# Reordering the last stage of a hybrid attention and DeltaNet block on eight cores: low parts ahead of the residuals, and half of the gate in two groups of 256 columns

## Chip, cores and metric

One Trainium2 chip, all 8 of its cores. Every core runs the same program on other data: each owns 128 of the 1024 tokens of the sequence. The metric is the device time of one execution in microseconds (us), that of the slowest core.

## What is computed

One encoder block with float32 inputs and outputs. What matters here is its end, after the two mixers and their merge:

```python
x = x + merged @ w_out[i]
h = rmsnorm(x, g_ffn[i])
gu = h @ w_gate_up[i]
x = x + (jax.nn.silu(gu[..., :D_FF]) * gu[..., D_FF:]) @ w_down[i]
ple_gate = jax.nn.sigmoid(rmsnorm(x, g_ple[i]) @ w_ple_gate[i])
x = x + ple_gate * (p[i] @ w_ple_proj[i])
return rmsnorm(x, g_final)
```

The model width is 1024, the feed-forward width 2816, the embedding p has 256 columns. `rmsnorm(x, g)` is x times the gain g, divided by the root of the mean square of x over its 1024 columns plus 1e-6. The gain can be multiplied in first and the division done after the product with the weights, since it is one number for a token.

## The kernel before

**High and low parts.** A float32 product is made of three passes of TensorE: each operand is split into a high part (rounded to the type fp32r) and a low part (what the rounding left), and high by high, high by low and low by high are added up in one accumulator. ScalarE makes the high parts (`make_hi`, L612, a copy of 128x1024 from `raw` into `w` or `wl`), VectorE the low parts (`make_lo`, L616, a subtraction of the same size).

**Weight blocks.** The weights stream from HBM in 136 blocks of 128x1024 float32 (512 KB), numbered 0 to 135 in the order in which TensorE uses them. SyncE issues their transfers (L709) into 14 buffers (16 for a while in an earlier stage); a transfer into a buffer waits until VectorE has made the low part of the block that was in it. Each engine's code is one list of instructions written by hand. `ahead.to(n)` in the code of ScalarE or VectorE makes the high or low parts of all blocks up to n that are not made yet, at that place in the list. The order of those calls among the other work is what the change touches. At the end the blocks are: 125 and 126 the last two of the down projection ("down", 10), 124 and 127 the two halves of p @ w_ple_proj ("proj", 0 and 1), 128 to 135 those of the gate ("ple"): 128 and 129 for output columns 0 to 511 with the first half of the sum over k, 130 and 131 for columns 512 to 1023 with that half, 132 to 135 the same for the second half of k. One block serves six matmuls of 512 columns (`stream`, L1667): two k by three passes.

**The end of the feed-forward part and the gate.** All that follows is on the core's own 128 tokens, in two halves of 512 columns (c = 0, 1).

1. TensorE finishes down (10, 0) and down (10, 1) in `pair_b`. VectorE adds each half to `x_res` (`residual`, L1352, which counts up `x_made`) and multiplies it by the gain into `xg` (L1355).
2. TensorE transposes each half of `xg` (L1673). ScalarE rounds the transposed half to its high part (`round_half`, L974) and VectorE makes its low part (`lo_half`, L1328), both into `hT`. TensorE computes ("proj", 1) between the two transposes.
3. TensorE computes the gate, 48 matmuls (L1667) into `acc[0]` and `acc[1]`. The first half of k needs `hT` 0 with its low part and block 128.
4. ScalarE squares `x_res` and sums over the columns (`squares`, L986; L989 adds epsilon to the first half's sum), and `own_rstd` (L994 and L996, a logarithm and an exponential) gives one over the root. That needs the table set with logarithm and exponential. Then it loads the table with the sigmoid (all loads are L759) and computes the two halves of `sig` (L1037), each after its half of the gate.
5. VectorE multiplies `sig` by the projection of p (L1399) and adds it to `x_res` (L1352).
6. ScalarE loads the logarithm's table again, squares both halves of the new `x_res`, and gets its scale. VectorE has made `xg` with the last gain (L1404) meanwhile. ScalarE scales half 0 into `out_sb` (L1043), VectorE half 1 (L1408), and SyncE stores both (L712).

In the list of VectorE, step 1 and 2 with the blocks among them read

```python
for c in range(2):
    ahead.to(last_block(("down", GROUPS - 1, 1) if c == 0 else ("proj", 1)))
    job_done(dve, ("down", GROUPS - 1, c))
    residual(c, pair_b[:, half_of(c)], 1)
lo_half(hT, 0, one[0][:, :], hT_hi, 3, hT_lo)
ahead.to(last_block(("ple", 0), HALF))
ahead.to(last_block(("ple", 1), HALF))
lo_half(hT, 1, one[1][:, :], hT_hi, 4, hT_lo)
ahead.to(N_BLOCKS)
```

so that the low part of block 127 comes between the residuals, and those of 128 to 131 between the two `lo_half`. In the list of ScalarE the high parts up to block 129 come ahead of the first `round_half`, 130 and 131 after it, 132 to 135 after the second, and the squares of step 4 after all of them.

Of the kernel before, what the change touches and what calls it, by code (L numbers as in the profile page):

```python
# [12 lines left out]
CORES, P, D = 8, 128, 1024  # L13
S = 1024
KT = D // P
HALF = KT // 2
# [16 lines left out]
GROUP = 256  # L33
GROUPS = D_FF // GROUP
EPS = 1e-6
# [352 lines left out]
def hybrid_block(nc, x_t, x_own, p_t, blocks, consts_d, masks_d, params_d, gains_d, bias_d, out_d, gc_rows):  # L388
    f32, f32r = mybir.dt.float32, mybir.dt.float32r
    ALU, ACT, AX = mybir.AluOpType, mybir.ActivationFunctionType, mybir.AxisListType  # L390

    ctx = ExitStack()
    with ctx:
# [71 lines left out]
        x_res = at("x_res", [P, D], f32, 18 * K)  # L465
# [50 lines left out]
        def w_columns(n, a, part):  # L516

            w = w_part(n, a)
            return w[:, part, :] if EARLY_W <= w_slot(n) < EARLY_W + MID_W else w[:, part * BANK:(part + 1) * BANK]
# [21 lines left out]
        def by_head(bank):  # L541
            return bank.rearrange("p (h i) -> p h i", i=P)
# [9 lines left out]
        ya_ps = [by_head(one[1])] * (PAIRS - 1) + [by_head(pair_a[:, 0:BANK])]  # L552

        SCORE_ORDER = ((0, 0, 0), (1, 2, 0), (0, 1, 0), (1, 4, 0), (0, 2, 1), (1, 0, 2), (0, 3, 0), (1, 1, 0), (0, 4, 2), (1, 3, 4))
        turn_ps, state_ps = by_head(one[0]), by_head(one[1])
        kq_ps, q_ps = by_head(pair_b[:, 0:BANK]), by_head(pair_b[:, BANK:2 * BANK])

# [8 lines left out]
        def sems(names):  # L566
            return [sem(n) for n in names.split()]
# [29 lines left out]
            "yT_ready yT_hi yT_lo merged_made mT_ready mT_hi mT_lo")  # L597
        x_made, x_sq, xg_made, hT_ready, hT_hi, hT_lo, rstdx_made = sems(
            "x_made x_sq xg_made hT_ready hT_hi hT_lo rstdx_made")
        sil_made, hid_made, hidT_ready, hidT_hi, hidT_lo, p_hi, p_lo, sig_made, out_act, out_dve, merge_read, z_made = sems(  # L600
            "sil_made hid_made hidT_ready hidT_hi hidT_lo p_hi p_lo sig_made out_act out_dve merge_read z_made")

# [30 lines left out]
        def job_done(eng, name):  # L633
            eng.wait_ge(multiplied, JOB_MARK[name])
# [7 lines left out]
        def last_block(name, end=None):  # L642

            return LATE[name].pieces[-1 if end is None else end - 1][0]
# [10 lines left out]

        def half_of(c):
            return slice(c * BANK, (c + 1) * BANK)

        def col(a, t, h):
            return a[:, t * B_HEADS + h:t * B_HEADS + h + 1]  # L660
# [91 lines left out]
        def _(act):  # L752
# [9 lines left out]
            def log_exp():  # L762
                table("natural_log_exp_and_others")
# [208 lines left out]
            def round_half(dst, c, src, ready, count, made, scale=1.0):  # L972
                act.wait_ge(ready, count)
                A(dst[:, 4 * c:4 * c + 4, :], by_head(src), ACT.Copy, scale=scale).then_inc(made, 1)  # L974
# [6 lines left out]

            def squares(n, c):

                log_exp()
                act.wait_ge(x_made, 2 * n + c + 1)
                A(junk[:, half_of(c)], x_res[:, half_of(c)], ACT.Square, accum_out=ssx[:, 2 * n + c:2 * n + c + 1])  # L986
                act.drain()
                if c == 0:
                    A(ss_eps[:, n:n + 1], ssx[:, 2 * n:2 * n + 1], ACT.Identity, bias=eps_col, scale=1.0 / D)  # L989
                    act.drain()  # L990

            def own_rstd(n):

                A(ln_x[:, n:n + 1], ssx[:, 2 * n + 1:2 * n + 2], ACT.Ln, bias=ss_eps[:, n:n + 1], scale=1.0 / D)  # L994
                act.drain()
                A(rstd_x[:, n:n + 1], ln_x[:, n:n + 1], ACT.Exp, scale=-0.5).then_inc(rstdx_made, 1)  # L996

            ahead.to(makeable(last_block(("out", 1), HALF)))
            round_half(hT[0], 0, pair_a[:, half_of(0)], hT_ready, 1, hT_hi)
            squares(0, 0)  # L1000
            ahead.to(makeable(last_block(("out", 0))))
            round_half(hT[0], 1, pair_a[:, half_of(1)], hT_ready, 2, hT_hi)
# [6 lines left out]
            for i in range(GROUPS + 1):  # L1009
# [6 lines left out]
                if i >= 1:  # L1016
# [5 lines left out]
                      ).then_inc(hidT_hi, 1)  # L1022
                    if 2 <= i < GROUPS:
                        ahead.to(last_block(("down", i - 2, 1)) + 4)
            ahead.to(last_block(("ple", 0), HALF))
            round_half(hT[0], 0, one[0][:, :], hT_ready, 3, hT_hi)
            ahead.to(last_block(("ple", 1), HALF))
            round_half(hT[0], 1, one[1][:, :], hT_ready, 4, hT_hi)
            ahead.to(N_BLOCKS)
            for c in range(2):  # L1030
                squares(1, c)
            own_rstd(1)
            act.drain()
            table("sigmoid_and_others")
            for c in range(2):
                job_done(act, ("ple", c))
                A(sig[c][:, :], acc[c][:, :], ACT.Sigmoid, scale=rstd_x[:, 1:2]).then_inc(sig_made, 1)  # L1037
            for c in range(2):
                squares(2, c)
            own_rstd(2)  # L1040
            act.drain()
            act.wait_ge(xg_made, 5)
# [3 lines left out]
        def _(dve):  # L1046
# [303 lines left out]
            def residual(c, src, gain):  # L1350

                TTs(x_res[:, half_of(c)], x_res[:, half_of(c)], src, ALU.add).then_inc(x_made, 1)  # L1352
                if gain is not None:
                    dve.drain()
                    TTs(xg[:, half_of(c)], x_res[:, half_of(c)], gains[:, gain, half_of(c)], ALU.mult  # L1355
                        ).then_inc(xg_made, 1)
# [28 lines left out]
                    if 2 <= i < GROUPS:  # L1385
                        ahead.to(last_block(("down", i - 2, 1)) + 4)
            for c in range(2):
                ahead.to(last_block(("down", GROUPS - 1, 1) if c == 0 else ("proj", 1)))
                job_done(dve, ("down", GROUPS - 1, c))
                residual(c, pair_b[:, half_of(c)], 1)  # L1390
            lo_half(hT, 0, one[0][:, :], hT_hi, 3, hT_lo)
            ahead.to(last_block(("ple", 0), HALF))
            ahead.to(last_block(("ple", 1), HALF))
            lo_half(hT, 1, one[1][:, :], hT_hi, 4, hT_lo)
            ahead.to(N_BLOCKS)
            for c in range(2):
                dve.wait_ge(sig_made, c + 1)
                job_done(dve, ("proj", c))
                TTs(sig[c][:, :], sig[c][:, :], pair_a[:, half_of(c)], ALU.mult)  # L1399
                dve.drain()  # L1400
                residual(c, sig[c][:, :], None)
            dve.drain()
            for c in range(2):
                TTs(xg[:, half_of(c)], x_res[:, half_of(c)], gains[:, 2, half_of(c)], ALU.mult).then_inc(xg_made, 1)  # L1404
# [6 lines left out]
        def _(pe):  # L1411
# [4 lines left out]
            def marked(last, name, i):  # L1416
                if (name, i) in MARKED:
                    last.then_inc(multiplied, 1)
# [237 lines left out]
                        widen()  # L1656
                    piece(j, i)

            def stream(name, x, out, start=0, end=None, begins=True, ends=True):

                pieces = LATE[name].pieces
                for i in range(len(pieces))[start:end]:
                    n, part, k = pieces[i]
                    if i == start or pieces[i - 1][0] != n:
                        lo_wait(pe, n)
                    for a, b in PASSES:
                        last = mm(out, x[a][:, k, :], w_columns(n, b, part), start=(begins and i == 0 and a + b == 0),  # L1667
                                  stop=(ends and i == len(pieces) - 1 and a == 1))
                    marked(last, name, i)

            def turn_half(out, src, ready):
                for n in range(4):
# [100 lines left out]
            turn_half(one[1], xg[:, half_of(1)], hT_ready)  # L1773
            for part in range(2):
                pe.wait_ge(hT_lo, 3 + part)
                for c in range(2):
                    stream(("ple", c), hT, acc[c][:, :], part * HALF, (part + 1) * HALF)


def constants():  # L1780
# [90 lines left out]
```

## Time and profile before

| | us |
|---|---|
| runs, median of 3 | 453.83 (452.97 to 454.55) |
| the profiled execution, its own time | 453.2 |
| span of its slowest core (core 1), first to last instruction | 451.4 |
| spans of the eight cores | 445.4 to 451.4 |
| TensorE busy on core 1 | 422.6 (94%) |
| VectorE busy | 335.2 (74%) |
| ScalarE busy | 267.4 (59%) |

A row of the time line is a run of like instructions: the start in us from the core's first instruction, the time from the first's start to the last's end, engine, line, operation, output<-inputs, shapes, and xcount; in brackets, how long the engine sat idle before it and what ended that. PE is TensorE, PEld its weight loads, DVE VectorE, ACT ScalarE, SPq the queue of SyncE.

### The profile page before, as it was taken

What the parts mean: (1) busy time and instruction counts of PE and PEld (TensorE: products, weight loads), DVE (VectorE), ACT (ScalarE), POOL (GpSimd) and SP (SyncE); (2) the same over time, 40 slices, a digit from 0 to 9 for tenths busy, and PEclk for the clock granted to TensorE, in tenths of its full rate; (3) what the DMA queues carried; (4) which work ended last, traced back from release to release, by engine and by line L of the source; (5) the groups of instructions that cost most, each with busy time, mean ns of one, the idle gap of its engine ahead of it and who ended that gap; (6) DMA issues with size and microseconds to landing.
All of it is one profiled execution on the core that took longest, in us unless ns stands there. A gap on an engine that the chain in (4) does not pass through costs nothing.

```text
span 451.4 us, 7542 instructions; the slowest of 8 cores (445.4 to 451.4 us)
## 1 busy us (share of the span) xinstructions
PE 422.6 (94%) x2885; PEld 364.4 (81%) x2885; DVE 335.2 (74%) x515; ACT 267.4 (59%) x463; POOL 23.1 (5%) x52
## 2 busy tenths in 40 slices
PE   5999999999999779999999899999989999999992
PEld 2769999999988579999999678877766788888771
DVE  2934987687898862356696698658988999899694
ACT  4933585983031334533222799785696986886695
POOL 1000100422000053000000000000000000000000
PEclk9799999999999959999999999999999999999997
DMA  7995481211114212131431899989999999999901
GB/s 199 327 268 168 81 203 48 70 37 36 47 51 154 76 57 87 48 141 48 152 105 48 258 309 333 347 293 356 293 327 304 294 327 346 341 299 341 366 28 46
DMA packets 24228, 86.45 MB, mean 192 GB/s; under 512 B 2784, under 2 KB 3072, under 8 KB 23808
## 3 DMA queue, kind: packets, MB, share of 16 engines
q1 hardware_dynamic: 21312, 76.38, 51.1%
q10 hardware_dynamic: 2096, 6.96, 5.0%
q0 software_dynamic: 784, 2.62, 3.1%
q8 instruction: 23, 0.38, 0.3%
q14 instruction: 13, 0.11, 0.1%
HBM read 84.89 MB, written 0.54 MB: 189 GB/s over the span
## 4 chain that ended last, share of the span: by engine, by line
PE 64%; DVE 21%; ACT 5%; DVEq 4%; issue 3%; DMA 2%; ACTq 1%; SPq 0%
PE acc L1667 15%; PE acc L1443 12%; PE six L1667 7%; PE six L1443 6%; PE six L1502 5%; DVE w L616 4%; PE acc L1432 3%; DVE kvb L1085 3%; PE acc L1439 3%; DVE wl L616 2%; DVE Y L1225 2%; DVE solved L1222 2%; DMA x_sb<-x_t 2%; PE six L1565 2%; PE six L1523 1%
## 5 line engine op out<-in xcount | busy, mean ns | idle before, releaser
L616 DVE TENSOR_TENSOR w<-raw,w 128x1024 fp32r<-128x1024 f32 x62 | 73.8, 1220 | 11.3 <-ACT w L612 8.2
L612 ACT ACTIVATE w<-raw 128x1024 fp32r<-128x1024 f32 x62 | 63.1, 1053 | 21.3 <-PE acc L1443 7.4
L616 DVE TENSOR_TENSOR wl<-raw,wl 128x1024 fp32r<-128x1024 f32 x54 | 63.3, 1218 | 2.7 <-ACT wl L612 2.5
L1443 PE MATMUL acc<-h_new,w 128*128 128x320 f32 x376 | 64.0, 320 | 0.0
L1443 PEld LDWEIGHTS acc<-h_new,w 128*128 128x128 f32 x376 | 58.0, 194 | 0.1
L612 ACT ACTIVATE wl<-raw 128x1024 fp32r<-128x1024 f32 x54 | 53.3, 1054 | 0.1
L1667 PE MATMUL acc<-wl,hT 128*128 128x512 f32 x204 | 49.4, 393 | 2.0 <-DVE wl L616 1.1
L1667 PEld LDWEIGHTS acc<-wl,hT 128*128 128x128 f32 x204 | 37.8, 188 | 11.2 <-issue 1.6
L759 ACT ACT_TABLE_LOAD x19 | 24.4, 1283 | 16.0 <-PE six L1555 6.1
L1085 DVE SCALAR_TENSOR_TENSOR kvb<-convin,params,kvb 128x1024 f32<-128x1024 f32 x24 | 30.8, 1285 | 1.8
L1443 PE MATMUL six<-h_new,w 128*128 128x320 f32 x184 | 29.6, 311 | 0.0
L1443 PEld LDWEIGHTS six<-h_new,w 128*128 128x128 f32 x184 | 27.9, 190 | 0.0
L1667 PE MATMUL acc<-w,hT 128*128 128x512 f32 x108 | 26.4, 393 | 0.5 <-DVE w L616 0.5
L1432 PE MATMUL acc<-w,h_new 128*128 128x512 f32 x96 | 24.6, 399 | 0.8 <-DVE w L616 0.8
L1667 PEld LDWEIGHTS acc<-w,hT 128*128 128x128 f32 x108 | 20.2, 188 | 5.4 <-DVE w L616 0.9
L1432 PEld LDWEIGHTS acc<-w,h_new 128*128 128x128 f32 x96 | 17.5, 188 | 5.0 <-DVE w L616 1.4
L1667 PE MATMUL six<-wl,hidT 128*128 128x512 f32 x78 | 20.1, 403 | 0.0
L1432 PE MATMUL acc<-h_new 128*128 128x512 f32 x72 | 18.6, 401 | 1.4 <-DVE h_new L616 1.4
L896 ACT ACTIVATE w__92<-six 128x512 f32<-128x512 f32 x8 | 4.8, 596 | 25.1 <-PE six L1502 25.1
L616 DVE TENSOR_TENSOR h_new<-raw,h_new 128x1024 fp32r<-128x1024 f32 x16 | 19.1, 1220 | 0.4 <-ACT h_new L612 0.4
L1439 PE MATMUL acc<-h_new,w 128*128 128x264 f32 (+1 forms) x128 | 19.0, 305 | 0.0
L1443 PE MATMUL acc<-h_old,w 128*128 128x384 f32 x88 | 18.2, 349 | 0.0
(256 smaller groups left out, 738.3 us busy)
## 6 DMA issues: line engine op xcount, KB each, us to landing
raw<-blocks SPq DMA_DIRECT2D x132, 512.0 KB, 9.9
x_sb<-x_t SPq DMA_DIRECT2D x8, 512.0 KB, 11.0
bias<-bias ACTq DMA_DIRECT2D x4, 640.0 KB, 7.6
aT_all<-masks ACTq DMA_DIRECT2D x1, 2048.0 KB, 15.8
aT_all<-gc_rows POOLq DMA_DIRECT2D x1, 2048.0 KB, 16.7
raw_own<-blocks SPq DMA_DIRECT2D x4, 512.0 KB, 4.3
gains<-gains ACTq DMA_DIRECT2D x1, 1536.0 KB, 13.1
Lc<-aT_all POOLq DMA_DIRECT2D x16, 32.0 KB, 2.0
```

The costliest lines, as they stand in the source:

```text
L612: nc.scalar.activation(w_part(n, 0), raw_block(n), ACT.Copy).then_inc(hi_made, 1)
L616: nc.vector.tensor_tensor(w_part(n, 1), raw_block(n), w_part(n, 0).bitcast(f32), ALU.subtract).then_inc(lo_made, 1)
L759: nc.scalar.preload_act_table_set(name)
L1085: last = STT(dst, moved(buf, s), tap(f, CONV - 1 - s), dst, ALU.mult, ALU.add)
L1222: TTs(step_of, X[:, k + 1:, k:k + 1].to_broadcast([P, rest, k]), Y[:, k:k + 1, 0:k].to_broadcast([P, rest, k]), ALU.mult)
L1225: TTs(Y[:, k + 1:, 0:k], Y[:, k + 1:, 0:k], step_of, ALU.subtract)
L1432: last = mm(bank_of(j), h_new[:, a, k, window(job.tokens)], w_columns(n, b, part), start=(first and a + b == 0), stop=(end and a == 1))
L1439: last = mm(both, w[a], h_new[:, :, k, window(job.tokens)], start=(first and a == 0), stop=(end and a == 1))
L1443: last = mm(bank_of(j)[:, :job.width], w_part(n, a)[:, part * P:(part + 1) * P], h, start=(first and a + b == 0), stop=(end and a == 1))
L1502: last = mm(out[:, h, :], left(h), right(h), start=True, stop=True)
L1565: last = mm(kk_ps[:, t, :], k_t, k_t, start=True, stop=True)
L1667: last = mm(out, x[a][:, k, :], w_columns(n, b, part), start=(begins and i == 0 and a + b == 0), stop=(ends and i == len(pieces) - 1 and a ...
```

## The change

Four things change, all in the last 30 us.

- VectorE makes the low parts of blocks 127 and 128 ahead of residual 0 (before: 127 between the residuals, 128 after `lo_half` 0) and that of block 129 between the residuals.
- ScalarE makes the high part of block 130 ahead of `round_half` 0, loads the logarithm's table there and squares half 0 of `x_res`; it squares half 1 and computes the scale right after `round_half` 1, ahead of the high parts of 132 to 135.
- Gate columns 512 to 1023 are computed as two groups of 256 columns ("quarters"), one in `acc[1]` and one in the free bank `pair_b`, first quarter 0 and then quarter 1 for each half of k. So 24 matmuls of 512 columns become 48 of 256. ScalarE and VectorE take the sigmoid, the product and the addition for each quarter on its own.
- The square of half 0 of the last `x_res` moves between the sigmoids of the two quarters, under the sigmoid's table. Its epsilon step moves to VectorE. The load of the logarithm's table stands right behind the last sigmoid.

```diff
+        quarters_ps = [acc[1][:, 0:GROUP], pair_b[:, 0:GROUP]]
...
             def squares(n, c):
-                log_exp()
                 act.wait_ge(x_made, 2 * n + c + 1)
...
             round_half(hT[0], 0, pair_a[:, half_of(0)], hT_ready, 1, hT_hi)
+            log_exp()
             squares(0, 0)
...
-            ahead.to(last_block(("ple", 0), HALF))
+            ahead.to(last_block(("ple", 0), HALF) + 1)
+            log_exp()
+            squares(1, 0)
             round_half(hT[0], 0, one[0][:, :], hT_ready, 3, hT_hi)
             ahead.to(last_block(("ple", 1), HALF))
             round_half(hT[0], 1, one[1][:, :], hT_ready, 4, hT_hi)
+            squares(1, 1)
+            own_rstd(1)
             ahead.to(N_BLOCKS)
-            for c in range(2):
-                squares(1, c)
-            own_rstd(1)
             act.drain()
             table("sigmoid_and_others")
-            for c in range(2):
-                job_done(act, ("ple", c))
-                A(sig[c][:, :], acc[c][:, :], ACT.Sigmoid, scale=rstd_x[:, 1:2]).then_inc(sig_made, 1)
-            for c in range(2):
-                squares(2, c)
+            job_done(act, ("ple", 0))
+            A(sig[0][:, :], acc[0][:, :], ACT.Sigmoid, scale=rstd_x[:, 1:2]).then_inc(sig_made, 1)
+            for q in range(2):
+                if q == 0:
+                    act.wait_ge(quarter_ready, 1)
+                else:
+                    act.wait_ge(x_made, 5)
+                    A(junk[:, half_of(0)], x_res[:, half_of(0)], ACT.Square, accum_out=ssx[:, 4:5])
+                    act.drain().then_inc(x_sq, 1)
+                    job_done(act, ("ple", 1))
+                A(sig[1][:, part_of(q)], quarters_ps[q], ACT.Sigmoid, scale=rstd_x[:, 1:2]).then_inc(sig_made, 1)
+            log_exp()
+            act.wait_ge(x_made, 7)
+            A(junk[:, half_of(1)], x_res[:, half_of(1)], ACT.Square, accum_out=ssx[:, 5:6])
+            act.wait_ge(eps_made, 1)
+            act.drain()
             own_rstd(2)
...
             for c in range(2):
-                ahead.to(last_block(("down", GROUPS - 1, 1) if c == 0 else ("proj", 1)))
+                ahead.to(last_block(("proj", 1)) + 1 + c)
                 job_done(dve, ("down", GROUPS - 1, c))
                 residual(c, pair_b[:, half_of(c)], 1)
             lo_half(hT, 0, one[0][:, :], hT_hi, 3, hT_lo)
-            ahead.to(last_block(("ple", 0), HALF))
             ahead.to(last_block(("ple", 1), HALF))
             lo_half(hT, 1, one[1][:, :], hT_hi, 4, hT_lo)
             ahead.to(N_BLOCKS)
-            for c in range(2):
-                dve.wait_ge(sig_made, c + 1)
-                job_done(dve, ("proj", c))
-                TTs(sig[c][:, :], sig[c][:, :], pair_a[:, half_of(c)], ALU.mult)
+            dve.wait_ge(sig_made, 1)
+            job_done(dve, ("proj", 0))
+            TTs(sig[0][:, :], sig[0][:, :], pair_a[:, half_of(0)], ALU.mult)
+            dve.drain()
+            residual(0, sig[0][:, :], None)
+            job_done(dve, ("proj", 1))
+            for q in range(2):
+                dve.wait_ge(sig_made, 2 + q)
+                gated, kept = sig[1][:, part_of(q)], x_res[:, part_of(2 + q)]
+                TTs(gated, gated, pair_a[:, part_of(2 + q)], ALU.mult)
                 dve.drain()
-                residual(c, sig[c][:, :], None)
+                TTs(kept, kept, gated, ALU.add).then_inc(x_made, 1)
+                if q == 0:
+                    dve.wait_ge(x_sq, 1)
+                    TS(ss_eps[:, 2:3], ssx[:, 4:5], 1.0 / D, EPS, ALU.mult, ALU.add).then_inc(eps_made, 1)
...
-            def stream(name, x, out, start=0, end=None, begins=True, ends=True):
+            def stream(name, x, out, start=0, end=None, begins=True, ends=True, q=None):
...
+                        w = w_columns(n, b, part) if q is None else w_columns(n, b, part)[:, part_of(q)]
...
-                for c in range(2):
-                    stream(("ple", c), hT, acc[c][:, :], part * HALF, (part + 1) * HALF)
+                stream(("ple", 0), hT, acc[0][:, :], part * HALF, (part + 1) * HALF)
+                for q in range(2):
+                    last = stream(("ple", 1), hT, quarters_ps[q], part * HALF, (part + 1) * HALF, q=q)
+                    if q == 0 and part == 1:
+                        last.then_inc(quarter_ready, 1)
```

## Rows read from the trace of the kernel before

**Rows 1.** Spans and granted TensorE clock by core.

```profile
core 1: 451.4 us, clock 0.976
core 2: 449.6 us, clock 0.984
core 4: 447.9 us, clock 0.984
```

**Rows 2.** Chain that ended last, core 1, from 380 us: start, us, what.

```profile
430.37 1.15 DVE wl L616
...
443.62 1.30 ACTq L987
```

**Rows 3.** Time line of TensorE, core 1, 419 to 449 us.

```profile
424.18 2.96 PE L1667 MATMUL six<-wl,hidT 128*128 128x512 f32 x12
427.31 0.66 PE L1673 MATMUL six<-consts,xg 128*128 128x128 f32 x4 [0.16 <-DVE xg L1355]
428.44 1.66 PE L1667 MATMUL six<-wl,pT_ple 128*128 128x512 f32 x6 [0.48 <-DVE wl L616]
...
431.65 1.62 PE L1667 MATMUL acc<-wl,hT 128*128 128x512 f32 x6 [1.11 <-DVE wl L616]
...
437.24 5.65 PE L1667 MATMUL acc<-wl,hT 128*128 128x512 f32 x24
```

**Rows 4.** Gate matmuls, core 1: window, PE and PEld busy, clock, DMA share, GB/s.

```profile
431.60:443.00 11.40, 11.24 (x48) 8.93 (x48) 1.00 0.01 1
```

**Rows 5.** Time line of VectorE, core 1, 417 to 449 us.

```profile
417.92 0.41 DVE L1383 TENSOR_TENSOR hidT<-six,hidT 128x256 fp32r<-128x256 f32 x1
...
421.60 1.23 DVE L616 TENSOR_TENSOR wl<-raw,wl 128x1024 fp32r<-128x1024 f32 x1 [0.16 <-ACT wl L612]
425.78 0.69 DVE L1352 TENSOR_TENSOR x_res<-x_res,six 128x512 f32<-128x512 f32 x1 [2.96 <-PE six L1667]
...
427.17 1.22 DVE L616 TENSOR_TENSOR wl<-raw,wl 128x1024 fp32r<-128x1024 f32 x1
...
429.69 0.68 DVE L1328 TENSOR_TENSOR hT<-six,hT 128x512 fp32r<-128x512 f32 x1
```

**Rows 6.** Time line of ScalarE, core 1, 417 to 449 us.

```profile
417.01 0.47 ACT L1015 ACTIVATE sil<-acc,rstd_x 128x256 f32<-128x256 f32 x1 [1.98 <-PE acc L1667]
...
420.51 3.04 ACT L612 ACTIVATE wl<-raw 128x1024 fp32r<-128x1024 f32 x3
423.74 1.06 ACT L612 ACTIVATE w<-raw 128x1024 fp32r<-128x1024 f32 x1 [0.19 <-DMA raw<-blocks]
428.00 0.60 ACT L974 ACTIVATE hT<-six 128x512 fp32r<-128x512 f32 x1 [3.20 <-PE six L1673]
...
434.99 1.28 ACT L759 ACT_TABLE_LOAD   x1
...
442.93 0.69 ACT L1037 ACTIVATE sig<-acc,rstd_x 128x512 f32<-128x512 f32 x1 [2.03 <-PE acc L1667]
...
444.93 0.63 ACT L986 ACTIVATE junk<-x_res 128x512 f32<-128x512 f32 x1
...
446.08 0.63 ACT L986 ACTIVATE junk<-x_res 128x512 f32<-128x512 f32 x1
...
447.52 0.72 ACT L1043 ACTIVATE out_sb<-xg,rstd_x 128x512 f32<-128x512 f32 x1
```

**Rows 7.** SyncE's issue of block 130, core 1: issued when, and time to landing.

```profile
L709 SPq DMA_DIRECT2D raw<-blocks x1: 328/328/328, 407.6 to 407.6; - x1
...
DMA to landing us min/median/max: 17.4/17.4/17.4
```

**Rows 8.** Time line of core 4, all engines, 421.5 to 422.9 us.

```profile
421.58 1.06 ACT L612 ACTIVATE w<-raw 128x1024 fp32r<-128x1024 f32 x1 [0.25 <-DMA raw<-blocks]
...
422.31 0.69 DVE L1352 TENSOR_TENSOR x_res<-x_res,six 128x512 f32<-128x512 f32 x1 [2.96 <-PE six L1667]
```

**Rows 9.** Time line of TensorE, core 1, 200 to 246 us: matmuls of 256 columns.

```profile
240.81 2.13 PE L1439 MATMUL acc<-h_new,w 128*128 128x256 f32 x16
```

**Rows 10.** Groups by form on core 1: busy us, mean ns of one, idle before.

```profile
L1439 PE MATMUL acc<-h_new,w 128*128 128x256 f32 x64 | 8.5, 285 | 0.0
```

More of the change, by code:

```diff
@@ L599, in hybrid_block @@
             "x_made x_sq xg_made hT_ready hT_hi hT_lo rstdx_made")
+        eps_made, quarter_ready = sems("eps_made quarter_ready")
         sil_made, hid_made, hidT_ready, hidT_hi, hidT_lo, p_hi, p_lo, sig_made, out_act, out_dve, merge_read, z_made = sems(
@@ L657, in half_of, with part_of @@
             return slice(c * BANK, (c + 1) * BANK)
+        def part_of(q):
+            return slice(q * GROUP, (q + 1) * GROUP)
         def col(a, t, h):
@@ L1666, in stream @@
                     for a, b in PASSES:
-                        last = mm(out, x[a][:, k, :], w_columns(n, b, part), start=(begins and i == 0 and a + b == 0),
+                        w = w_columns(n, b, part) if q is None else w_columns(n, b, part)[:, part_of(q)]
+                        last = mm(out, x[a][:, k, :], w, start=(begins and i == 0 and a + b == 0),
                                   stop=(ends and i == len(pieces) - 1 and a == 1))
-                    marked(last, name, i)
+                    if q != 0:
+                        marked(last, name, i)
+                return last
             def turn_half(out, src, ready):
```

## The prediction

> **What bounds the kernel now.** First the spans by core: the time is core 1's, 1.8 us ahead of the next [rows 1], and the profiled execution took 453.2 us against its span of 451.4. Then the chain of work that ended last, from 420 us on, since the change lies there. It runs through TensorE, then leaves it twice. The first exit is the low part of block 128, 1.15 us of VectorE on the chain [rows 2], for which the gate's first matmul sat idle 1.11 us [rows 3]. The second comes after the gate's last matmul: 1.30 us of table load [rows 2] and the ScalarE work around it. The time line of TensorE shows what ran: the down projection ends at 427.14, the gate runs from 431.65 to 442.89 without a gap (11.24 of 11.40 us busy, granted clock 1.00, the upper level of 2.4 GHz) [rows 3, 4]. The time line of VectorE shows a hole of 2.96 us ahead of residual 0, at 425.78 [rows 5]. That of ScalarE shows a hole of 3.20 us ahead of rounding half 0 at 428.00 [rows 6], and behind the gate an unbroken run: sigmoid at 442.93, table load, square 0 at 444.93, square 1 at 446.08, the output at 447.52 [rows 6]. The change fills both holes and shortens that run.
>
> **1. VectorE's low parts move into its hole.** Block 126's ends at 422.83 [rows 5]. The high parts of 126, 127 and 128 are one run that ends at 423.55, one each 1.0 us [rows 6], so 127 can follow at once and ends near 424.05, and 128 near 425.3. That is two times 1.22 us [rows 5] in a hole that ends at 425.78: 0.5 us to spare, so residual 0 isn't moved. Block 129 takes the place that 127 has between the residuals (start 427.17 [rows 5]); its high part is done at 424.80 [rows 6]. Residual 1, both gains and the low part of half 0 (429.69, 0.68 us) then stand where they stood. Block 128's 1.15 us are gone from the chain. What is late next is that low half itself, which ends at 430.37. The gate began 0.13 us behind the end of its releaser (431.52 on the chain, 431.65 [rows 2, 3]), so it now begins at 430.5: 1.15 us gained. ("proj", 1) waits no longer for block 127 (0.48 us idle [rows 3]), but behind it TensorE waits for the second transpose's input anyway, so this is worth nothing. Transfers: all are issued by 415 us and wait on the low parts of blocks up to 121, made long before; no transfer and no queue of SyncE or GpSimd is moved past anything.
>
> **2. ScalarE's work moves into its hole, and here the margin is thin.** Block 129's high part ends at 424.80. Block 130 was issued at 407.6 and landed 17.4 us later, at 425.0 [rows 7]. Its high part (1.06), the table load (1.30 with its gaps [rows 2]) and the square with its epsilon step (1.15, from 444.93 to 446.08 [rows 6]) end at 425.0 + 1.06 + 1.30 + 1.15 = 428.5. Rounding half 0 slips from 428.00 to 428.5 and ends at 429.1; VectorE asks for it at 429.69. So the slip costs nothing, with 0.55 us to spare. If block 130 lands d later, the gate begins d - 0.55 later. Square 0 itself waits for residual 0 (done 426.47), before the table is in. Behind rounding half 1 come square 1 and the scale (about 1.4 us), then the high parts of 132 to 135 (3.9) and the sigmoid's table: all done near 437.9, and half 0 of the gate ends after that, at 439.2. The low parts of 130 to 135 follow VectorE's freed time and are 1 us ahead of TensorE throughout, as I step them through; cost nothing.
> By the Trainium skill (ScalarE: Activation LUTs, What ACT_TABLE_LOAD costs) a switch of tables is about 1283 ns of load and 1380 ns of drain, 2.66 us together. The row shows 1.30 from one activation's end to the next one's start, so here the load's half of it agrees and the drain isn't paid. By the page's figure rounding half 0 would be 0.8 us late, and the time would be 451.9 by the profiled execution instead of 451.1.
>
> **3. The gate's second half in 48 matmuls of 256 columns.** The 24 of 512 took 5.65 us [rows 3]. This stretch has none of 256, but an earlier one has 16 with a new stationary block each, in 2.13 us [rows 9], 285 ns being one's own length [rows 10]: (2.13 - 0.285) / 15 = 0.123 us from start to start. So 47 x 0.123 + 0.285 = 6.07 us, 0.42 more. Bounds: below, half of 5.65/24 each, which makes nothing more; above, each as long as one of 512, 5.65 more. I take the row, as it is the same form. With the 5.59 us of the 24 that stay (431.65 to 437.24 [rows 3]), the gate ends at 430.5 + 5.59 + 6.07 = 442.16, against 442.89: 0.73 gained so far.
>
> **4. Behind the gate.** The last sigmoid is over 256 columns: 0.47 instead of 0.69 [rows 6], 0.22 less. Square 0 with its sum's steps (1.15 [rows 6]) leaves the run, since it stands ahead of that sigmoid. Is it hidden? Gate half 0 ends at 439.2 (24 matmuls of 512 and 24 of 256 after 430.5). Its sigmoid, product and addition are 3 x 0.69 [rows 5, 6] with gaps of 0.05, so x is there at 441.4, and the square and its sum (0.79, as from 446.08 on) end at 442.2: exactly when the gate ends. The new wait for x therefore costs 0 to 0.3 us; behind it stand ScalarE's last sigmoid and all after it. I take 0. Quarter 0's sigmoid fits ahead of it (the quarter ends at 440.7). VectorE's last product and addition, 2 x 0.41 [rows 5] instead of 2 x 0.69, lie beside the 1.30 of the load. The new event that passes the epsilon step from VectorE was raised long before, 0.05 at most. The run is then 442.2 + 0.47 + 1.30 + 1.44 (446.08 to 447.52 [rows 6]) + 0.05 = 445.46 for the start of the output. The stores behind it don't change.
>
> **Sum.** 447.52 - 445.46 = 2.06, so 2.1 us: 1.15 for the start of the gate, minus 0.42 for the narrow matmuls, plus 1.15 + 0.22 - 0.05 for the tail. The execution of 453.2 becomes 451.1. The runs' median is 0.63 above that execution, so I give 451.7, 0.5% less.
>
> **The rivals.**
> - *The rounding of half 0 takes the place of block 128.* On core 4 block 129 landed at 421.6, 0.7 us ahead of residual 0 at 422.31 [rows 8]; on core 1 it was 2.0 us ahead. With 1.26 us from one landing to the next, as on core 1, block 130 comes at 422.85, rounding half 0 starts at 426.4 and VectorE has it 0.75 late: 0.4 of the 1.15 is left. Core 4 is 3.5 us behind core 1 [rows 1] and doesn't set the time. If the core that does is like it: gain 1.3, so 451.9, with the median 452.5. I give it 15%.
> - *The new order on ScalarE costs what the square saves.* x comes 0.3 us or more late and the sigmoid of the last quarter with it: gain 1.2 to 1.8. For it speaks that I find no slack; against it, that each duration is from a row. 8% for as much as would bring the gain under 1.36.
> - *Slower: the narrow matmuls don't get shorter.* If a new stationary block sets the pace, a matmul of 256 takes what one of 512 takes, 0.235, and the gate is 5.65 us longer instead of 0.42: 456.3, with the median 456.9. It decides for slower by over 0.3% from 0.20 us for one on. Against it stand the 0.123 of [rows 9], same operand types, other weights each time. 4%.
> By the Trainium skill (TensorE: Matmul & The Clock Gate, Part 3, What overlaps and what doesn't) a weight load overlaps running matmuls only if it goes to another row group. All here use all rows, so a load (the page's 128 columns / 1.2 GHz, 107 ns) and 109 ns of matmul would stand one behind the other, 0.216, and the time be near 455.5. That would make 512 columns 0.32; the trace shows 0.235, so it doesn't agree.
> - *The granted clock falls in the gate.* It is 1.00 there and the idle time ahead of it gets shorter; at 1.2 GHz it would be up to 11 us more. 1%.
>
> **How the numbers follow.** About 0.3% (1.36 us) can be told from no change. Forecast 72%, rivals as above. In the forecast's own range the gain is 1.5 to 2.6. Faster by over 0.3%: those 72% and a third of the first rival, 77%. Same 18%, slower 5%. The range reaches from a gain of 3.3 (all bounds at their best, and the scatter of medians of three) to 0.6, which holds the first two rivals: 450.5 to 453.2.
>
> **What would show it.** Low parts of 127 and 128 done before residual 0; the gate's first matmul behind the low half (L1328), 1.2 us after the second gain; 48 matmuls of 256 at 0.123; no square between the last sigmoid's table load and square 1; from the gate's end to the output 3.3 us instead of 4.6. It is wrong if block 130 isn't there when ScalarE has made 129, or if the 256-column matmuls miss their row.

## Result and profile after the change

| | before | after |
|---|---|---|
| runs, median of 20 each (us) | 453.63 | 451.6 |
| ratio of the two, 95% interval | | 0.9952 (0.9936 to 0.9969) |
| profiled execution, its own time | 453.2 | 451.15 |
| span of its slowest core | 451.4 (core 1) | 449.4 (core 5) |

The change makes the kernel 0.48% faster, 2.2 us (interval 1.4 to 2.9); 0.5% and 451.7 were forecast. The ratio leaves out the executions in which the cores of one die ran at a lower clock, so it isn't quite the ratio of the two medians.

Spans differ by several us between executions and between cores, from stages ahead of the change: in the execution before, residual 0 starts at 419.85 us on core 0 and at 425.78 on core 1. So the parts are read on a stretch that starts behind those stages: from the start of residual 0 of the down projection on VectorE to the start of ScalarE's scaling into the output. I call it the end stretch. In the kernel before it is 447.52 - 425.78 = 21.74 us [rows 5, 6], and 21.73 to 21.76 on all eight cores. After the change it is 445.47 - 425.92 = 19.55 on core 5, 19.55 to 19.58 on seven of the eight cores, and 19.75 on core 0.

TensorE of the changed kernel, core 5, time line; the lines that were L1667 and L1673 are L1693 and L1701 now:

```profile
427.44 0.66 PE L1701 MATMUL six<-consts,xg 128*128 128x128 f32 x4 [0.16 <-DVE xg L1372]
427.86 1.64 PE L1693 MATMUL six<-wl,pT_ple 128*128 128x512 f32 x6
429.96 0.66 PE L1701 MATMUL six<-consts,xg 128*128 128x128 f32 x4 [0.46 <-DVE xg L1372]
430.56 1.65 PE L1693 MATMUL acc<-wl,hT 128*128 128x512 f32 x6
...
440.44 1.60 PE L1693 MATMUL six<-wl,hT 128*128 128x256 f32 x12
```

("proj", 1) follows the transposes without a wait, TensorE then waits for `xg` 1 (0.46) instead, and the gate starts 4.64 behind the residual instead of 5.87. Two things end within 0.1 us of each other right there: the low half at 430.50, for which the first weight load of the gate waits, and the second transposes, which keep TensorE itself busy until the gate starts. The chain that ended last goes through the transposes, and so through block 129's low part between the residuals:

```profile
427.39 1.14 DVE w L618
...
429.21 0.70 DVE xg L1372
...
429.96 0.66 PE six L1701 x4
```

```profile
430.56 1.22 PEld L1693 LDWEIGHTS acc<-wl,hT 128*128 128x128 f32 x6 [0.18 <-DVE hT L1345]
```

The gate ends at 442.04, 11.48 us after its start (11.24 before [rows 4]). The window of the gate, with the busy time of PE and PEld, granted clock, share of DMA and GB/s:

```profile
430.50:442.10 11.60, 11.47 (x72) 10.27 (x72) 1.00 0.04 16
```

VectorE, same core. The low parts of 126, 127 and 128 are one run now, and the hole of 2.96 us ahead of residual 0 [rows 5] has shrunk to 0.69:

```profile
421.73 3.50 DVE L618 TENSOR_TENSOR wl<-raw,wl 128x1024 fp32r<-128x1024 f32 x3 [0.16 <-ACT wl L614]
425.92 0.69 DVE L1369 TENSOR_TENSOR x_res<-x_res,six 128x512 f32<-128x512 f32 x1 [0.69 <-PE six L1693]
...
429.82 0.68 DVE L1345 TENSOR_TENSOR hT<-six,hT 128x512 fp32r<-128x512 f32 x1
```

ScalarE, same core:

```profile
425.40 1.06 ACT L614 ACTIVATE w<-raw 128x1024 fp32r<-128x1024 f32 x1 [0.16 <-DMA raw<-blocks]
426.48 1.28 ACT L764 ACT_TABLE_LOAD   x1
427.77 0.63 ACT L990 ACTIVATE junk<-x_res 128x512 f32<-128x512 f32 x1
...
428.93 0.60 ACT L979 ACTIVATE hT<-six 128x512 fp32r<-128x512 f32 x1
...
439.20 0.69 ACT L1042 ACTIVATE sig<-acc,rstd_x 128x512 f32<-128x512 f32 x1 [1.57 <-PE acc L1693]
440.64 0.48 ACT L1051 ACTIVATE sig<-acc,rstd_x 128x256 f32<-128x256 f32 x1 [0.75 <-PE acc L1693]
441.41 0.63 ACT L1048 ACTIVATE junk<-x_res 128x512 f32<-128x512 f32 x1 [0.30 <-DVE x_res L1369]
441.95 0.19 ACT L1048 ACTIVATION_READ_ACCUMULATOR junk<-x_res 128x1 f32 x1
442.25 0.47 ACT L1051 ACTIVATE sig<-six,rstd_x 128x256 f32<-128x256 f32 x1
442.74 1.28 ACT L764 ACT_TABLE_LOAD   x1
444.03 0.63 ACT L1054 ACTIVATE junk<-x_res 128x512 f32<-128x512 f32 x1
...
445.47 0.72 ACT L1060 ACTIVATE out_sb<-xg,rstd_x 128x512 f32<-128x512 f32 x1
```

Block 130 landed 0.54 us ahead of the residual, its high part, the table load and the square fill the hole, and rounding half 0 (L979) starts 3.01 behind the residual, where it was 2.22 [rows 6]. Behind the gate one square is left. The last sigmoid starts 0.21 us after the gate's end, and the chain of waits says why: it doesn't come from the gate's end any more but from its first half, through the first sigmoid, the product, the new x and its square:

```profile
436.42 2.76 PE acc L1693 x12
...
439.20 0.70 ACT sig L1042
...
439.92 0.69 DVE sig L1414
...
440.69 0.70 DVE x_res L1369
...
441.41 0.63 ACT junk L1048
```

### The profile page after: what moved, and what is told of

It is laid out like the page before. It is cut to its first block, busy times and chain, and to the rows that moved or that the text cites. A ratio compares the mean times of both kernels' runs of the same rounds, so it can differ in the third digit from the quotient of the medians.

```text
span 449.4 us, 7593 instructions; the slowest of 8 cores (443.6 to 449.4 us)
## 1 busy us (share of the span) xinstructions
PE 422.9 (94%) x2909; PEld 365.8 (81%) x2909; DVE 336.1 (75%) x518; ACT 267.1 (59%) x463; POOL 23.2 (5%) x52
## 4 chain that ended last, share of the span: by engine, by line
PE 64%; DVE 21%; ACT 5%; DVEq 4%; issue 3%; DMA 2%; ACTq 1%; SPq 0%
PE acc L1693 14%; PE acc L1468 12%; PE six L1693 7%; PE six L1468 6%; PE six L1527 5%; DVE w L618 4%; PE acc L1457 3%; DVE kvb L1102 3%; PE acc L1464 3%; DVE Y L1242 2%; DVE solved L1239 2%; DVE wl L618 2%; DMA x_sb<-x_t 2%; PE six L1590 2%; PE six L1548 1%
## 5 line engine op out<-in xcount | busy, mean ns | idle before, releaser
L1693 PE MATMUL acc<-wl,hT 128*128 128x512 f32 (+1 forms) x204 | 48.2, 387 | 0.9 <-DVE hT L1345 0.8
L1693 PEld LDWEIGHTS acc<-wl,hT 128*128 128x128 f32 x204 | 37.1, 188 | 9.6 <-DVE hT L1345 1.4
L1693 PE MATMUL acc<-w,hT 128*128 128x512 f32 (+1 forms) x108 | 25.1, 381 | 0.5 <-DVE w L618 0.5
L1693 PEld LDWEIGHTS acc<-w,hT 128*128 128x128 f32 x108 | 19.5, 188 | 5.0 <-DVE w L618 0.9
L1693 PE MATMUL six<-wl,hidT 128*128 128x512 f32 x78 | 20.1, 403 | 0.0
```

What stands on the lines that cost most here:

```text
L1693: last = mm(out, x[a][:, k, :], w, start=(begins and i == 0 and a + b == 0), stop=(ends and i == len(pieces) - 1 and a == 1))
```

## Experiments

Eight runs. All sizes below are of the end stretch, since the parts are too small for the runs' medians, whose intervals reach 0.18 to 0.27% each way. Four of the eight were executed once and are read by their traces alone: without ScalarE's new order (455.13 us), with the square behind (453.53), with block 131 ahead (453.31) and with groups of 128 columns (453.34). "Late" is said of a gate that starts more than 4.70 behind residual 0.

**The head alone** (both lists up to the scale of x, no quarters, the tail of before).

```diff
 # against the kernel before
-            ahead.to(last_block(("ple", 0), HALF))
+            ahead.to(last_block(("ple", 0), HALF) + 1)
+            log_exp()
+            squares(1, 0)
             round_half(hT[0], 0, one[0][:, :], hT_ready, 3, hT_hi)
...
+            squares(1, 1)
+            own_rstd(1)
             ahead.to(N_BLOCKS)
-            for c in range(2):
-                squares(1, c)
-            own_rstd(1)
...
-                ahead.to(last_block(("down", GROUPS - 1, 1) if c == 0 else ("proj", 1)))
+                ahead.to(last_block(("proj", 1)) + 1 + c)
...
-            ahead.to(last_block(("ple", 0), HALF))
             ahead.to(last_block(("ple", 1), HALF))
```

> The head alone: both engines' lists up to the scale of x are as after the change, the gate is 48 matmuls of 512 columns and all behind it as before. Measure: the end stretch, from the start of residual 0 of the down projection (VectorE) to the start of ScalarE's scaling into the output. It is 21.74 us on every core of the kernel before and 19.57 on seven of eight cores after the change. Theory (head and tail add up): the gate starts 4.64 behind the residual (5.87 before), lasts 11.24, and the tail behind it is the 4.63 of before, so 20.51. By the runs 0.27% faster than before. Rival (the gain of the head is mostly hidden by the sigmoid's chain behind the gate's first half): stretch above 21.2.

Measured: 20.53 to 20.57 on four cores, so a gain of 1.19. On the other four block 130 had landed late and the stretch was 20.85 to 21.63 (below). By the runs 0.9988 (0.9962 to 1.0013), not told from no change.

**The tail alone** (the changed kernel with both lists of before up to the scale of x).

```diff
 # against the changed kernel
-            ahead.to(last_block(("ple", 0), HALF) + 1)
+            ahead.to(last_block(("ple", 0), HALF))
-            log_exp()
-            squares(1, 0)
             round_half(hT[0], 0, one[0][:, :], hT_ready, 3, hT_hi)
...
-            squares(1, 1)
-            own_rstd(1)
             ahead.to(N_BLOCKS)
+            log_exp()
+            for c in range(2):
+                squares(1, c)
+            own_rstd(1)
...
-                ahead.to(last_block(("proj", 1)) + 1 + c)
+                ahead.to(last_block(("down", GROUPS - 1, 1) if c == 0 else ("proj", 1)))
...
+            ahead.to(last_block(("ple", 0), HALF))
             ahead.to(last_block(("ple", 1), HALF))
```

> The tail alone: both lists up to the scale of x are as before, the gate's second half is in two groups of 256 columns and all behind is as after the change. Theory: the gate starts at 5.87 behind residual 0 and lasts 11.48, its first half ends at 14.5, the last sigmoid waits 0.2 for the square of half 0, and the end stretch is 19.57 + 1.23 = 20.80; by the runs 0.2% faster than before. The sum of what head alone and tail alone gain would be the whole 2.17. Rival (the square moved between the sigmoids comes late, as the scale of x isn't there earlier than before): stretch above 21.2.

Measured: 20.65 to 20.77 on six cores, a gain of 0.97 to 1.09; 20.97 and 21.64 on the two where block 130 landed 1.17 and 1.62 us behind the residual. By the runs 0.9979 (0.9961 to 0.9997). Head (1.19) and tail (0.98) make 2.17: the parts add up.

**All but ScalarE's new order.**

```diff
 # against the changed kernel: ScalarE's list as before, VectorE's as after
-            ahead.to(last_block(("ple", 0), HALF) + 1)
-            log_exp()
-            squares(1, 0)
+            ahead.to(last_block(("ple", 0), HALF))
...
-            squares(1, 1)
-            own_rstd(1)
             ahead.to(N_BLOCKS)
+            log_exp()
+            for c in range(2):
+                squares(1, c)
+            own_rstd(1)
```

> All of the change but ScalarE's new order: block 130, the logarithm's table and the squares of the gate's norm stand where they stood before. Theory: the gate starts at 4.64 as after the change, but ScalarE has the sigmoid's table only at 14.4 behind residual 0, 1.15 later than the gate's first half ends (13.26). The first sigmoid, the new x and its square and with them the last sigmoid come 1.15 later: end stretch 20.7, of the gate start's 1.23 almost nothing left. Rival (ScalarE's order is off the path): 19.6.

Measured: the gate starts at 4.64 or 4.65 on all cores, and the stretch is 20.57 to 20.68. ScalarE on its slowest core, whose residual 0 starts at 428.92, 3.0 later than on the changed kernel's slowest core; with 1.0 more of end stretch that accounts for this execution's 455.13 us:

```profile
441.93 1.28 ACT L764 ACT_TABLE_LOAD   x1
443.23 0.69 ACT L1042 ACTIVATE sig<-acc,rstd_x 128x512 f32<-128x512 f32 x1
...
445.44 0.63 ACT L1048 ACTIVATE junk<-x_res 128x512 f32<-128x512 f32 x1 [1.15 <-DVE x_res L1369]
```

The first sigmoid stands right behind its table load, without a wait for the gate, at 14.31 behind the residual instead of 13.28. So without ScalarE's new order 1.0 us of the gain is lost: VectorE's moves the gate and little else. The two are worth 1.2 together; ScalarE's order without VectorE's wasn't run.

**The square behind the last sigmoid.**

```diff
 # against the changed kernel
-                    act.wait_ge(x_made, 5)
-                    A(junk[:, half_of(0)], x_res[:, half_of(0)], ACT.Square, accum_out=ssx[:, 4:5])
-                    act.drain().then_inc(x_sq, 1)
                     job_done(act, ("ple", 1))
...
             log_exp()
+            act.wait_ge(x_made, 5)
+            A(junk[:, half_of(0)], x_res[:, half_of(0)], ACT.Square, accum_out=ssx[:, 4:5])
+            act.drain()
+            A(ss_eps[:, 2:3], ssx[:, 4:5], ACT.Identity, bias=eps_col, scale=1.0 / D)
+            act.drain()
...
-            act.wait_ge(eps_made, 1)
...
-                if q == 0:
-                    dve.wait_ge(x_sq, 1)
-                    TS(ss_eps[:, 2:3], ssx[:, 4:5], 1.0 / D, EPS, ALU.mult, ALU.add).then_inc(eps_made, 1)
```

> All of the change, but the square of half 0 of the last x and its epsilon step stand on ScalarE behind the last sigmoid and the table load again. Theory: the last sigmoid starts at the gate's end (0.2 earlier), and 1.15 come on top behind the table: end stretch 20.5. Rival (the square between the sigmoids costs a wait as long as it saves): 19.6 to 19.8.

Measured: 20.45 and 20.57 on the two cores whose gate wasn't late; on them the gate's end and the output are 4.42 to 4.43 apart, against 3.43 in the changed kernel. The square's place is worth 0.9 to 1.0. Six cores had the gate late, and one, core 3, had a stretch of 23.55: its gate started at 6.08 and took 13.05. Windows of that core with TensorE's busy time and granted clock (DMA share and GB/s behind):

```profile
427.60:429.70 2.10, 0.66 (x4) 1.00 0.55 220
429.70:430.40 0.70, 0.68 (x3) 1.00 0.13 53
430.40:433.80 3.40, 3.40 (x10) 0.50 0.03 12
433.80:435.50 1.70, 1.70 (x14) 0.99 0.00 0
```

Here the rival of a late block 130 has a second price that I hadn't foreseen. TensorE ran only four transposes in the 2.1 us ahead of the gate, and 0.7 us after the gate's start the granted clock fell to 0.50, the lower level (1.2 GHz), for 3.4 us.

**Block 131 ahead of the rounding as well**, to make every core late.

```diff
-            ahead.to(last_block(("ple", 0), HALF) + 1)
+            ahead.to(last_block(("ple", 0), HALF) + 2)
```

> The changed kernel with block 131's high part ahead of rounding half 0 as well. Theory: the rounding starts 3.56 us behind the landing of block 131, some 1.3 us later than in the changed kernel, and the gate 1.37 behind that (4.64 if that is earlier): 5.0 to 6.5 by core. Where TensorE's idle time ahead of the gate gets long as on the one late core seen so far (gate at 6.08), the granted clock at the gate's start falls below 1.00 and the gate takes up to 1.6 us longer. Rival (the late core's long gate had another cause, such as late weight blocks): the clock stays at 1.00 with gates that start at 6.

Measured: gates start at 5.10 to 6.38, stretches of 19.92 to 20.95, and 22.87 on core 7, which started last. Its TensorE, and windows of it:

```profile
426.90 2.26 PE L1693 MATMUL acc<-wl,hT 128*128 128x512 f32 x6 [1.68 <-DVE hT L1345]
```

```profile
426.90:427.70 0.80, 0.80 (x3) 1.00 0.05 20
427.70:431.10 3.40, 3.40 (x10) 0.50 0.00 0
431.10:433.00 1.90, 1.90 (x16) 0.99 0.00 0
```

Six matmuls take 2.26 us there instead of 1.65, and the gate 13.06 instead of 11.48. Two other cores started at 6.03 and 6.09 and kept 1.00. So a late gate can cost another 1.6 us, and whether it does isn't fixed by its start alone.

**Block 130 behind the rounding**, one number away from the change; and **the change once more** on the same chip, unaltered.

```diff
-            ahead.to(last_block(("ple", 0), HALF) + 1)
+            ahead.to(last_block(("ple", 0), HALF))
             log_exp()
             squares(1, 0)
             round_half(hT[0], 0, one[0][:, :], hT_ready, 3, hT_hi)
```

> The changed kernel with one number less: ScalarE makes block 130's high part behind rounding half 0 and not ahead of it; the table load and the square stay ahead. Theory (the rounding is late on cores where block 130 lands late, by the landing + 3.56 us minus 3.27): now only block 129's landing counts, which is 1.3 to 1.9 us earlier, so the gate starts 4.64 us behind residual 0 on every core where 129 landed 0.25 us or more ahead of it, and the end stretch is 19.57 there. In the changed kernel and its variants 11 of 24 cores had the gate later than 4.70. By the runs: between equal to the change and 0.15% faster. Rival (the low part of 130 or 131 becomes late, since its high part is): a stall inside the gate's first 24 matmuls and a stretch above 19.7 on all cores.

> The changed kernel once more, on the same chip as its variant without block 130 ahead of the rounding: 0.4 to 0.5% faster than before by the runs. Cores where block 130 lands later than 0.29 us ahead of residual 0 start the gate late by the excess.

Measured: with block 130 behind, the gate starts at 4.64 or 4.65 and the stretch is 19.56 or 19.57 on all eight cores, though block 130 landed up to 0.78 behind the residual. The core where it did, core 2, ScalarE, then VectorE (residual 0 at 421.40):

```profile
420.96 1.06 ACT L614 ACTIVATE w<-raw 128x1024 fp32r<-128x1024 f32 x1 [0.74 <-DMA raw<-blocks]
422.04 1.28 ACT L764 ACT_TABLE_LOAD   x1
...
424.49 0.60 ACT L979 ACTIVATE hT<-six 128x512 fp32r<-128x512 f32 x1
424.98 2.00 ACT L614 ACTIVATE w<-raw 128x1024 fp32r<-128x1024 f32 x2
```

```profile
425.30 0.68 DVE L1345 TENSOR_TENSOR hT<-six,hT 128x512 fp32r<-128x512 f32 x1
```

There it is block 129 that holds ScalarE (0.74), and it left little room: rounding half 0 starts 3.09 behind the residual, and 3.27 is the latest that does no harm (below).

In the change once more seven cores have 19.55 to 19.58, and core 7, where block 130 landed at +0.29, has 20.12. Its TensorE and what held it:

```profile
428.31 1.64 PE L1693 MATMUL acc<-wl,hT 128*128 128x512 f32 x6 [0.52 <-DVE hT L1345]
```

By the runs, against the kernel before on this chip: 0.9946 (0.9921 to 0.9971) with block 130 behind, 0.9964 (0.9937 to 0.9991) for the change. The intervals overlap, so that it is faster than the change is not shown by times. What its one trace shows is that the gate starts no later than 4.65 behind residual 0 on any core.

The late cores all follow one sum. Block 130's high part, the table load and the square put rounding half 0 some 3.56 behind the landing. VectorE asks for the rounded half 3.90 behind residual 0, so a rounding of 0.6 us that starts by 3.27 does no harm, and a later one delays the gate by the excess. Five of the twelve late cores, behind residual 0, in us; the last column is 4.64 + (rounding - 3.27):

| kernel, core | block 130 lands | rounding half 0 | gate starts | by the sum |
|---|---|---|---|---|
| changed, 0 | 0.01 | 3.57 | 4.94 | 4.94 |
| change once more, 7 | 0.29 | 3.83 | 5.21 | 5.20 |
| head alone, 5 | 0.41 | 3.97 | 5.34 | 5.34 |
| head alone, 1 | 0.81 | 4.36 | 5.73 | 5.73 |
| square behind, 3 | 1.14 | 4.70 | 6.08 | 6.07 |

Of the 40 cores of the five kernels that make block 130, but not 131, ahead of the rounding, 12 had the gate later than 4.70. They aren't spread evenly: 10 are among the 16 cores of head alone and square behind, which ran on one chip, and 2 among the 24 of the other three. Why block 130 lands later in some executions isn't shown.

**What the end stretch doesn't see.** It begins with residual 0, and the change can delay that. VectorE now makes the low part of block 128 ahead of it, and on core 7 of the change once more that part came late: VectorE waited 1.47 for the high part, and residual 0 started right behind the low part, with no wait for TensorE. VectorE, then TensorE:

```profile
421.96 1.23 DVE L618 TENSOR_TENSOR wl<-raw,wl 128x1024 fp32r<-128x1024 f32 x1 [1.47 <-ACT wl L614]
423.11 0.68 DVE L1369 TENSOR_TENSOR x_res<-x_res,six 128x512 f32<-128x512 f32 x1
```

```profile
420.68 2.96 PE L1693 MATMUL six<-wl,hidT 128*128 128x512 f32 x12
424.62 0.65 PE L1701 MATMUL six<-consts,xg 128*128 128x128 f32 x4 [0.98 <-DVE xg L1372]
```

The first transpose sat idle 0.98 instead of the usual 0.16, so this core lost 0.82 on top of its late gate. The same idle time shows it on three more of the 64 cores with VectorE's new order: 1.23 on core 3 of square behind (the one with the long gate), 0.34 on core 2 with block 130 behind, 0.23 on core 0 of square behind. On the 16 cores with the old order, before and in the tail alone, it is 0.16. None of the four was the slowest core of its execution.

**The gate's second half in four groups of 128 columns.**

```diff
-        quarters_ps = [acc[1][:, 0:GROUP], pair_b[:, 0:GROUP]]
+        eighths_ps = [bank[:, 0:P] for bank in (acc[1], pair_b[:, 0:BANK], pair_b[:, BANK:2 * BANK], one[0])]
...
-                for q in range(2):
-                    last = stream(("ple", 1), hT, quarters_ps[q], part * HALF, (part + 1) * HALF, q=q)
+                for q in range(4):
+                    last = stream(("ple", 1), hT, eighths_ps[q], part * HALF, (part + 1) * HALF, q=q)
```

(Each matmul takes 128 weight columns, and the sigmoid of a quarter becomes two of 128 columns.)

> The changed kernel with the gate's second half in four groups of 128 columns in four banks: 96 matmuls instead of 48, the same columns in all; the sigmoids of two groups stand where one of a quarter stood. Theory (a weight load of some 0.11 us runs beside each matmul and sets the pace only when the matmul is shorter): 96 x 0.11 = 10.6 us, so the gate takes about 16.2 instead of 11.48, and the stretch 24.3 or more. Rival (columns alone count, as the equal time of 24 of 512 and 48 of 256 would have it too): gate about 11.6.

Measured: gate 16.44 to 16.49, stretch 24.51 to 24.55 on all cores. TensorE on the slowest core:

```profile
435.98 4.25 PE L1694 MATMUL acc<-wl,hT 128*128 128x512 f32 x24
440.07 4.18 PE L1694 MATMUL six<-wl,hT 128*128 128x128 f32 x36
```

The 36 matmuls of 128 columns start 0.11 apart, hardly less than the 0.12 for twice the columns, so at 128 the columns no longer set the pace. That the weight load does fits, since each matmul has one; another fixed cost of each matmul would look the same, and no run separates the two. The Trainium skill (TensorE: Matmul & The Clock Gate, LDWEIGHTS (loading the stationary operand)) has a load take its columns over 1.2 GHz, 107 ns here; the trace's pace of 0.11 agrees. By the Trainium skill (TensorE: Matmul & The Clock Gate, Part 3, What overlaps and what doesn't) loads of one row group don't overlap matmuls; as an estimate from its figures that would make 0.16 of these and 0.22 of the quarters, and the trace doesn't agree.

## Why the prediction was right

The end stretch was forecast to shrink by 2.06 us, and shrank by 2.17 to 2.19. Term by term, on core 5 after against core 1 before:

- **Start of the gate:** 1.15 forecast, 1.23 measured (4.64 against 5.87). The low half ends 0.06 ahead of it and the gate's first weight load waits for it, as forecast; but the second transposes end at the same time and hold TensorE too. The prediction named them only as what swallows the wait of ("proj", 1). To gain more, both would have to come earlier.
- **Residual 0 isn't moved:** this holds on core 5, where VectorE still sits idle 0.69 ahead of it. With a late block 128 it fails, by 0.07 to 1.07 us on 4 of 64 cores; the prediction had no rival for that.
- **ScalarE's thin margin:** rounding half 0 was forecast to start 0.5 later with nothing lost; it started 0.8 later (block 130 landed 0.27 later in relation to the residual than in the execution of [rows 7]) and nothing was lost on seven cores. By the forecast's margin a landing by 0.23 ahead of the residual is harmless; the sum above has 0.29, and fits each late core to 0.01. The prediction's sign of being wrong, that block 130 isn't there when ScalarE has made 129, was too strict: by its own rows 130 came at 425.0 and 129 was made at 424.80, and on core 5 ScalarE did wait 0.16 for it, without harm.
- **48 matmuls of 256 columns:** 0.42 more forecast, 0.24 measured. This term was mis-sized: 12 of them take 1.60 us, so (1.60 - 0.285) / 11 = 0.12 from start to start, and those of the first half of k 0.118. The 0.123 of [rows 9] is worked out from one run of 16; the median over all 64 of that form is 0.118 as well, and would have been the better price.
- **The last sigmoid's new wait:** forecast as 0 to 0.3 and taken as 0; it is 0.17. The rival by which it costs 0.3 or more is out.
- **Tail from the gate's end to the output:** 3.3 forecast, 3.43 measured, 4.63 before. The square's place is worth 0.9 to 1.0 by its own run; 1.15 less the wait was the term.
- **The sum:** 2.06 + 0.08 + 0.18 - 0.13 = 2.19. The narrow matmuls and the wait are one miss in part: the last 24 of the 48 took 2.86 instead of 2.96, but the last sigmoid no longer waits for them (the chain above leaves TensorE at 439.18), so this 0.10 comes back as wait. That the rest nearly cancels is luck.
- **The time itself:** that the profiled execution took 451.15 where 451.1 was forecast is luck too. It needs residual 0 of the slowest core to start where it did before (425.92 against 425.78), and among the slowest cores of the runs above that start goes as late as 428.92. The runs alone give 1.4 to 2.9 us.

The rival of the late block 130 is real: on core 0 of the very execution shown, and on 12 of 40 cores in all, the gate was late. It didn't set the time of the execution shown, since core 0 was not its slowest (446.6 against 449.4). I had priced it at 0.75 for core 4 of before and left out what a late gate does to the granted clock. The rival of a falling clock had 1%, since the idle time ahead of the gate gets shorter: on core 5 it does, from 1.11 to nothing, but on the two cores where the clock fell it was 1.39 and 1.68.

The table load costs 1.29 from its start to the next start (426.48 to 427.77). The Trainium skill (ScalarE: Activation LUTs, What ACT_TABLE_LOAD costs) adds a drain to it, 2.66 us together; on core 5 rounding half 0 would then start about 1.4 later (an estimate), past 3.27, and the gate be late. The trace agrees for the load and not for the drain.

What I had not priced is the cover that ScalarE's order gives to VectorE's: with VectorE's order and the tail, the gate is 1.23 earlier than with the tail alone and the output only 0.2 (20.57 against 20.76), as the sigmoid's table isn't in. ScalarE's order was costed as harmless, with no word on what its absence would cost: 1.0 of the 2.2.

## What to carry to other kernels

When one engine's stall is removed, look at what the engines behind the freed stage do in the same time: here ScalarE's table and scale had to come 1 us earlier, or the start won would have been lost at the first sigmoid. Work put into a hole should be work whose inputs are surely there: the table load and the square were, block 130 was late on 12 of 40 cores, and with its high part behind the rounding nothing was lost inside the gate on the eight cores of that trace. The same holds for block 128 ahead of residual 0. And a stretch that is measured from an instruction the change can delay doesn't show that delay: check what that instruction waits for. Splitting an output into narrower groups to shorten a tail is nearly free down to 256 columns and costs 5 us here at 128.

## What the hardware showed that I had not expected

- The granted clock fell from 1.00 to 0.50 (from 2.4 to 1.2 GHz) for 3.4 us on two cores, 0.7 and 0.8 us after the start of the gate. TensorE had stood idle for 1.39 and 1.68 us right ahead of the gate and had run only four transposes, behind another idle 0.46, in the stretch before that (on the first of the two, another 1.23 lay 2.5 us further back). The lower clock made the gate 1.6 us longer on 2 of the 4 cores that started it at 6.03 or later, and on none that started earlier. The other two had nearly the same idle times (1.33 and 1.39) and kept 1.00; what decides isn't shown.
- A matmul of 128, 256 or 512 columns with its weight load took 0.11, 0.12 and 0.23 us from start to start: between 128 and 256 columns the time hardly grows.
